# Output projection and routing moved into the attention pipeline's last steps, and the table of passes laid across partitions

**Profiler page.** One profiled execution on the slowest core, in us unless ns is written; L12 is line 12 of the kernel. 1 busy time (PEld: TensorE's weight loads), 2 busy tenths in 40 slices (PEclk: granted clock), 3 DMA queues, 4 the chain that ended last, 5 costly groups with the idle time before them and its releaser, 6 DMA issues. The chain is left out here.

```text
span 2792.5 us, 38817 instructions
## 1 busy us (share of the span) xinstructions
PE 2540.9 (91%) x11958; PEld 1946.5 (70%) x11959; DVE 1692.8 (61%) x2619; ACT 1327.3 (48%) x1806; POOL 269.5 (10%) x360
## 2 busy tenths in 40 slices
PE   6899999985992899999999999999999999994897
PEld 5566777764452677788787878798879988873343
DVE  6556543331246688777677766866776667663453
ACT  3344444431000666656666655655655566652121
POOL 1111010010022100000000000000000000001230
PEclk8999999975995899999999999999999999997898
DMA  3054414802342899966969876966966668574541
GB/s 118 8 196 136 136 54 136 279 8 95 107 99 79 315 348 367 346 227 238 325 221 351 312 259 221 362 219 217 337 250 220 218 229 325 208 267 151 199 144 53
DMA packets 323442, 585.04 MB, mean 210 GB/s; under 512 B 17416, under 2 KB 98824, under 8 KB 323312
## 3 DMA queue, kind: packets, MB, share of 16 engines
q1 hardware_dynamic: 296512, 498.40, 50.8%
q0 software_dynamic: 16192, 47.11, 5.1%
q10 hardware_dynamic: 10672, 38.67, 4.0%
HBM read 497.05 MB, written 87.08 MB: 209 GB/s over the span
## 5 line engine op out<-in xcount | busy, mean ns | idle before, releaser
L1563 DVE TENSOR_TENSOR e_lo<-e_raw,e_hi 128x2048 fp32r<-128x2048 f32 x346 | 790.5, 2286 | 178.5 <-ACT e_hi L1395 178.5
L1395 ACT ACTIVATE e_hi<-e_raw 128x2048 fp32r<-128x2048 f32 x346 | 658.6, 1911 | 173.5 <-PE e_prod L1333 91.3
L1293 PE MATMUL e_prod<-e_xT,e_hi 128*128 128x448 f32 x1456 | 486.7, 385 | 1.7 <-ACT e_y L1420 1.7
L1295 PE MATMUL e_prod<-e_xT,e_lo 128*128 128x224 f32 x1664 | 410.5, 267 | 0.0
L1271 PE MATMUL e_prod<-e_hi,e_xT 128*128 128x512 f32 x1216 | 397.5, 398 | 0.0
L1295 PEld LDWEIGHTS e_prod<-e_xT,e_lo 128*128 128x128 f32 x1664 | 326.2, 196 | 6.1 <-issue 2.1
L1293 PEld LDWEIGHTS e_prod<-e_xT,e_hi 128*128 128x128 f32 x1456 | 283.3, 195 | 22.3 <-ACT e_y L1420 4.9
L1271 PEld LDWEIGHTS e_prod<-e_hi,e_xT 128*128 128x128 f32 x1216 | 230.8, 190 | 55.0 <-issue 2.2
L1271 PE MATMUL e_prod<-e_lo,e_xT 128*128 128x512 f32 x608 | 242.2, 398 | 0.9 <-issue 0.9
L1333 PE MATMUL e_prod<-e_hi,e_act_hi 128*128 128x512 f32 x568 | 229.5, 404 | 0.0
L1333 PE MATMUL e_prod<-e_hi,e_act_lo 128*128 128x512 f32 x568 | 224.2, 395 | 0.0
(11 more groups left out here) (291 smaller groups left out, 3628.5 us busy)
## 6 DMA issues: line engine op xcount, KB each, us to landing
e_raw<-in_w_e_dram SPq DMA_DIRECT2D x384, 1024.0 KB, 9.5
scratch_y<-m_zeros SPq DMA_DIRECT2D x23, 2048.0 KB, 11.7
scratch_y<-e_y ACTq DMA_DIRECT2D x32, 512.0 KB, 8.2
m_w_raw<-in_w_in_dram SPq DMA_DIRECT2D x24, 512.0 KB, 4.4
scratch_y<-e_y ACTq DMA_DIRECT2D x13, 384.0 KB, 9.6
m_prob<-in_x_dram SPq DMA_DIRECT2D x8, 512.0 KB, 3.7
scratch_mix<-m_mix ACTq DMA_DIRECT2D x8, 512.0 KB, 4.4
c_w_out<-in_w_out_dram SPq DMA_DIRECT2D x4, 1024.0 KB, 7.9
```

Of the source, the lines that this page charges most:

```text
L1293: nc.tensor.matmul(out[:, :, 0:BR], w_hi[:, k, cols], xT[:, kk, :, :], start=kk == 0, stop=False)
L1295: ins = nc.tensor.matmul(out[:, 1, 0:BR], w_lo[:, k, cols], xT[:, kk, 0, :], start=False, stop=False)
L1395: nc.scalar.activation(hi[c % (AHEAD + 1)][:, :, :], raw[c % RAW][:, :, :], ACT.Copy).then_inc(s("hi"), 1)
L1563: nc.vector.tensor_tensor(lo[slot][:, :, :], raw[c % RAW][:, :, :], hi[slot][:, :, :].bitcast(F32), ALU.subtract).then_inc(s("lo"), 1)
```

**Starting point.**

| what | value |
|---|---|
| time, median of 3 runs | 2793.8 us (2791.93 to 2796.78) |
| profiled execution | 2794.19 us, its span 2792.5 us |
| TensorE busy | 2540.9 us (91%) |
| VectorE busy | 1692.8 us (61%) |
| ScalarE busy | 1327.3 us (48%) |
| GpSimd busy | 269.5 us (10%) |
| mean granted TensorE clock | 0.942 |

**Reference program.**

```python
mixed = jnp.concatenate([d_out.reshape(b, s, DIFF_WIDTH), f_out.reshape(b, s, FOX_WIDTH)], axis=-1)
h = h + mixed @ w_out                              # (1024, 1024) @ (1024, 1024)
xf = rms_norm(h, g_moe).reshape(n, d)
logits = xf @ w_router + b_router                  # 32 experts
top_vals, top_idx = lax.top_k(logits, TOP_K)       # TOP_K = 4
gates = jax.nn.softmax(top_vals, axis=-1)
...
dest = padded_starts[sorted_e] + (jnp.arange(a) - starts[sorted_e])   # rows sorted by expert
h = h + moe_experts(...)
```

**Change tried.** The route phase is gone. w_out is loaded in eight column groups in the first four steps of the last unit and split into rounded halves, into the tiles that held x for the input projections. From the sixth step of that unit on, one token block per step is read back, split and projected in rounded halves into the mixer's one projection bank, half a width at a time; one step later it is normalised and transposed, two steps later routed, three steps later counted, placed and scattered. The last unit's own output goes straight into the stage tile. Five of the 2 MB clears move between the stage loads. The table of passes is computed with one pass per partition, each partition over 32 experts, and brought to one partition by a matmul with ones. In the experts' phase the first two weight chunks are split ahead of the gathered tokens.

The core of the diff; the old route phase, which is removed whole with its table of passes, is printed above:

```diff
-    LAST_STEP = NG + 3
+    LAST_ATTENTION = NG + 3
+    LAST_UNIT = NG - NT
+    OUT = LAST_UNIT + 5
+    LAST_STEP = OUT + NT + 3
+    GROUPS = 3 * NU + D // P
...
+        stage = [v[0], qT[0][:, :].rearrange("p (a t) -> p a t", t=P)]
+        x_again = kT[0]
+        h1 = negc[0]
+        hn = [w_raw[j][:, :, :].rearrange("p a t -> p (a t)") for j in range(2)]
+        hT = mix[0][:, :].rearrange("p (a t) -> p a t", t=P)
+        big = qT[0][:, :].rearrange("p (a e) -> p a e", e=E_)
+        gates, dense = g["gates"], g["dense"]
...
+            if LAST_UNIT <= n_step < LAST_UNIT + 4:
+                return 3 * NU + 2 * st, 3 * NU + 2 * st + 1
...
+                if group >= 3 * NU:
+                    c0 = (group - 3 * NU) * P
+                    sp.wait_ge(s("w_lo"), group - 1)
+                    sp.dma_start(w_raw[group % 2][:, :, :],
+                                 dram["w_out"][0].rearrange("(k p) n -> p k n", p=P)[:, :, c0:c0 + P]
+                                 ).then_inc(s(f"w{group % 2}"), 16)
+                    return
...
-            for n in range(18, 23):
-                clear_rows(n)
-            for j in range(2):
-                sp.wait_ge(s(f"mix_out{j}"), 16 * NU // 2)
+            for group in range(3 * NU, GROUPS):
+                load_w(group)
+            for t in range(NT):
+                if t == 0:
+                    sp.wait_ge(s("mix_out0"), 16 * 4)
+                    sp.wait_ge(s("mix_out1"), 16 * 3)
+                    sp.wait_ge(s("o"), LAST_UNIT)
+                    sp.wait_ge(s("score0"), LAST_UNIT)
+                    sp.wait_ge(s("score1"), LAST_UNIT)
+                if t >= 2:
+                    sp.wait_ge(s("stage_lo"), t - 1)
+                sp.dma_start(stage[t % 2][:, 0:NU - 1, :],
+                             dram["mix"].rearrange("k p t -> p k t")[:, 0:NU - 1, t * P:(t + 1) * P]
+                             ).then_inc(s(f"stage{t % 2}"), 16)
+                if t:
+                    sp.wait_ge(s("h1"), 2 * t)
+                sp.dma_start(x_again[:, :], dram["x"][0, ds(t * P, P), :]).then_inc(s("x_again"), 16)
+                if t < 5:
+                    clear_rows(18 + t)
...
+                if group >= 3 * NU:
+                    c0 = (group - 3 * NU) * P
+                    act.wait_ge(s("projected"), 6 * NU)
+                    nc.scalar.activation(x_hi[:, :, c0:c0 + P], w_raw[group % 2][:, :, :], ACT.Copy).then_inc(s("w_hi"), 1)
+                    return
...
+            def high_stage(t):
+                act.wait_ge(s("mix"), LAST_UNIT + t + 1)
+                act.wait_ge(s(f"stage{t % 2}"), 16 * (t // 2) + 16)
+                if t >= 2:
+                    act.wait_ge(s("out"), 2 * t - 2)
+                nc.scalar.activation(w_hi[t % 2][:, :, :], stage[t % 2][:, :, :], ACT.Copy).then_inc(s("stage_hi"), 1)
+            def square_h(t):
+                act.wait_ge(s("h1"), 2 * t + 2)
+                if t >= 2:
+                    act.wait_ge(s(f"hn_out{t % 2}"), 16 * (t // 2))
+                    act.wait_ge(s("h_turned"), t - 1)
+                nc.scalar.activation(hn[t % 2], h1[t % 2][:, :], ACT.Square, accum_out=h_ssq[:, t % 2:t % 2 + 1]
+                                     ).then_inc(s("h_ssq"), 1)
+                act.dma_start(dram["h1"][ds(t * P, P), :], h1[t % 2][:, :]).then_inc(s(f"h1_out{t % 2}"), 16)
+            def store_hn(t):
+                act.wait_ge(s("hn"), t + 1)
+                act.dma_start(dram["hn"][ds(t * P, P), :], hn[t % 2]).then_inc(s(f"hn_out{t % 2}"), 16)
+            def copy_hT(t):
+                act.wait_ge(s("h_turned"), t + 1)
+                if t:
+                    act.wait_ge(s("routed"), t)
+                else:
+                    act.wait_ge(s("mix_out0"), 16 * 4)
+                nc.scalar.activation(hT, turned[:, :, :], ACT.Copy).then_inc(s("hT"), 1)
+            def gate(t):
+                act.wait_ge(s("neg_top"), t + 1)
+                nc.scalar.activation(gates[:, t * TOPK:(t + 1) * TOPK], top[:, 0:TOPK], ACT.Exp, bias=neg_top[:, 0:1],
+                                     accum_out=gsum[:, 0:1]).then_inc(s("gates"), 1)
...
+                if 0 <= n - OUT - 1 < NT:
+                    square_h(n - OUT - 1)
+                if 0 <= n - OUT + 1 < NT:
+                    high_stage(n - OUT + 1)
...
+                if 0 <= n - OUT - 1 < NT:
+                    store_hn(n - OUT - 1)
+                    copy_hT(n - OUT - 1)
+                if 0 <= n - OUT - 2 < NT:
+                    gate(n - OUT - 2)
...
+            def project_out(t, n):
+                if n:
+                    pe.wait_ge(s("h1"), 2 * t + 1)
+                else:
+                    pe.wait_ge(s("stage_lo"), t + 1)
+                    if t == 0:
+                        pe.wait_ge(s("w_lo"), GROUPS)
+                        bank_read(pe, 6 * NU - 1)
+                    else:
+                        pe.wait_ge(s("h1"), 2 * t)
+                    if t >= 3:
+                        pe.wait_ge(s("logits"), t - 2)
+                        if t > 3:
+                            pe.wait_ge(s("place_read"), t - 3)
+                for k in range(KD):
+                    for j, (a, w) in enumerate(((w_hi, x_hi), (w_hi, x_lo), (w_lo, x_hi))):
+                        ins = nc.tensor.matmul(proj[:, :], a[t % 2][:, k, :], w[:, k, n * HALF:(n + 1) * HALF],
+                                               start=k == 0 and j == 0, stop=k == KD - 1 and j == 2)
+                ins.then_inc(s("out"), 1)
+            def turn_h(t):
+                pe.wait_ge(s("hn"), t + 1)
+                pe.wait_ge(s("mix"), min(LAST_UNIT + t + 4, NG))
+                if t:
+                    pe.wait_ge(s("hT"), t)
+                for k in range(KD):
+                    ins = nc.tensor.transpose(turned[:, k, :], hn[t % 2][:, k * P:(k + 1) * P], ident[:, :])
+                ins.then_inc(s("h_turned"), 1)
+            def route(t):
+                pe.wait_ge(s("h1"), min(2 * t + 6, 2 * NT))
+                if t + 2 >= NT and t:
+                    pe.wait_ge(s("logits"), t)
+                    if t > 1:
+                        pe.wait_ge(s("place_read"), t - 1)
+                pe.wait_ge(s("hT"), t + 1)
+                for k in range(KD):
+                    ins = nc.tensor.matmul(proj[:, 0:E_], hT[:, k, :], w_r[:, k, :], start=k == 0, stop=k == KD - 1)
+                ins.then_inc(s("routed"), 1)
+            def count(t):
+                if t + 1 == NT:
+                    pe.wait_ge(s("logits"), NT)
+                    pe.wait_ge(s("place_read"), NT - 1)
+                pe.wait_ge(s("chosen"), t + 1)
+                pe.wait_ge(s("chosen_sum"), t + 1)
+                nc.tensor.matmul(proj[:, E_:2 * E_], earlier[:, :], chosen[:, :], start=True, stop=False)
+                nc.tensor.matmul(proj[:, E_:2 * E_], ones[:, :], chosen_sum[:, :], start=False, stop=True
+                                 ).then_inc(s("place"), 1)
...
+                if 0 <= n - OUT < NT:
+                    project_out(n - OUT, 0)
...
+                if 0 <= n - OUT < NT:
+                    project_out(n - OUT, 1)
+                if 0 <= n - OUT - 1 < NT:
+                    turn_h(n - OUT - 1)
+                if n == OUT + 2:
+                    pe.wait_ge(s("w_r"), 80)
+                    pe.wait_ge(s("ones"), 1)
+                if 0 <= n - OUT - 2 < NT:
+                    route(n - OUT - 2)
+                if 0 <= n - OUT - 3 < NT:
+                    count(n - OUT - 3)
+            pe.wait_ge(s("chosen_sum"), NT + 1)
+            pe.wait_ge(s("place_read"), NT)
+            nc.tensor.matmul(proj[:, 0:E_], ones[:, :], chosen_sum[:, :], start=True, stop=True).then_inc(s("place"), 1)
+            pe.wait_ge(s("spread"), 1)
+            nc.tensor.matmul(proj[:, 0:3 * NPASS], ones[0:NPASS, :], spread[0:NPASS, :, :].rearrange("p a n -> p (a n)"),
+                             start=True, stop=True).then_inc(s("tabled"), 1)
...
+            def low_stage(t):
+                dve.wait_ge(s("stage_hi"), t + 1)
+                if t >= 2:
+                    dve.wait_ge(s("out"), 2 * t - 2)
+                nc.vector.tensor_tensor(w_lo[t % 2][:, :, :], stage[t % 2][:, :, :], w_hi[t % 2][:, :, :].bitcast(F32),
+                                        ALU.subtract).then_inc(s("stage_lo"), 1)
+            def add_x(t, n):
+                dve.wait_ge(s("out"), 2 * t + n + 1)
+                if n == 0:
+                    dve.wait_ge(s("x_again"), 16 * t + 16)
+                    if t >= 2:
+                        dve.wait_ge(s(f"h1_out{t % 2}"), 16 * (t // 2))
+                    elif t == 0:
+                        dve.wait_ge(s("negc_d"), 24)
+                at = slice(n * HALF, (n + 1) * HALF)
+                nc.vector.tensor_tensor(h1[t % 2][:, at], proj[:, :], x_again[:, at], ALU.add).then_inc(s("h1"), 1)
+            def mean_h(t):
+                dve.wait_ge(s("h_ssq"), t + 1)
```

(164 more changed lines are left out.)

336 lines of the change are left out of this document (56 added, 280 removed).

**Outcome.** Change in run time: -1.1%.

The kernel after takes 2760.15 us, the median of four runs (2759.85 to 2764.91). Four runs of the kernel before, the three of the table and one more, have a median of 2795.29 us. The ratio is 0.9889, its 95% interval 0.9872 to 0.9906: 35 us less, outside the range that was forecast, on the fast side.

A forecast was written before the change was run, and what follows sets the result against it. The prediction took the old kernel as attention steps, a gap and projections run one after the other, then a serial VectorE chain; -78 and +72 us sum to -6, giving 2788 us, range 2766 to 2811.

The forecast's parts named there:

- two sums: Whole change: 78 us of old time goes and 72 us of new cost comes, a net -6 us.
- Rounded halves, +45 us: Output projection: 24 rounded products, 9.8 us a half, replace 16 fp32 instructions, 7 us; sixteen halves cost 45 us more.
- Attention beside the projections at full clock, -29 us: Last attention steps: their work at full clock beside a busy TensorE takes 27 us, 29 less.
- bank handoffs, +9 us: Projection halves, routing and count share one PSUM bank; halves wait for VectorE's addition, about 9 us more in all.
- the strongest way to the other side: New steps: ScalarE, held by a stage load behind a clear and by the gate, lengthens eight by 4 us; about 2820 us.
- The gap, -30 us: Between the last attention steps and the first projections: the gap goes, about 30 us less.
- Table with passes on partitions, -15 us: Chain from the counts to the table: 24.4 us becomes 10 with passes on partitions, 15 less.
- Tail to the counts, +12 us: From the last projection half to the counts: 26.4 us becomes 38, since blocks trail their projection by three steps; 12 more.
- Experts' weights split ahead of the tokens, -4 us: Experts' opening: splitting weights before x gives some 4 us.
- Split of w_out, +6 us: Splitting w_out, in steps of the last unit that were waiting anyway, costs 6 us.

**Why the prediction was wrong.**

The prediction was 2788 us, 2766 to 2811: two sums, 78 us gone and 72 us come, that nearly cancel. Measured is 2760.15 us, 35 less than the kernel before. The main cause of the gain is the phase boundary that is gone, with the 22.7 us in which TensorE waited for the route phase's first load. Loading w_out early in the old kernel shortened that wait to 13.1 us and gave 10 to 11 us of time; that the other 13.1 us went with the boundary is read from the traces. Next comes the shorter table, 24.4 to 9.9 us, of which the wait for the last scatter took half back. That these gains were not eaten up, as predicted, is due to the rounded products, which cost no more than the fp32 ones: with fp32 products in their place the new kernel took 2762.11 us.

The step that failed is the price of a rounded product.

- **Rounded halves, +45 us: the failed step.** The prediction took the mean duration of a rounded product in the old kernel's input projections, 0.41 us, times 24, and so 9.8 us for a half of a token block's projection, against 7.0 for the fp32 half. The fp32 half it had priced in another way, by 14 instructions that took 6.17 us in a row, 0.44 us each, where the mean duration of these instructions was 0.626. The products overlap: in the new kernel each lasts 0.39 us and starts 0.233 us after the one ahead of it. A half is 5.6 us, 1.4 less than fp32, and 16 halves are 22 us less, not 45 more. The old kernel's input projections had shown that distance too: their products started at 508.55, 508.78, 509.02 and 509.25 us. So the price of one in a row of many is here the distance between two starts, not the mean duration. The Trainium skill, "Trainium Kernel Development and Optimization", section Performance Expectations, says that busy time of matmuls is a bad measure of how close a kernel is to roofline, because they are pipelined; this trace agrees that they are, with 0.39 us of duration at 0.233 us from start to start. The Trainium skill, "FP8 and Floating Point Precision", section TensorE Precision Notes, gives four passes for a true fp32 product; the trace is in line with that, with 7.03 / 8 = 0.88 us for a fp32 product and 0.233 for a rounded one, 3.8 times. A run shows the step to be wrong: by the predicted price, the new kernel with its fp32 products put back would have taken up to 45 us less, and it took 2 us more. The run also shows that the cheaper half is not the gain.
- **Attention beside the projections at full clock, -29 us, and bank handoffs, +9 us.** The attention of the last steps was to take 29 us less beside a busy TensorE, and the one bank that all projections share was to cost 9 us of waiting. With the price corrected, these two and the products make -42 us (-29 - 22 + 9). Measured is -9.7 (200.1 us of attention and projections before, 190.4 after). The waits on the bank came as said, 5.9 us for VectorE's additions and 2.2 for its copies of the counts. The difference of 32 is mostly the 2 MB clears between the stage loads: ScalarE stood 11.30 us for a stage tile behind a clear, TensorE 7.00 us for ScalarE's copy of the attention weights, and the clock was 0.78 from 675 to 760 us. With the five clears put back to where they were, this stretch took 163.3 us, 27 less, and the kernel 2729.35 us, 31 less. The mechanism had been named, as the strongest way to the other side, at 32 us (8 steps of 4), but the sum held nothing for it; it did come, at about that size.
- **The gap, -30 us.** It was 22.7 us of waiting; the 7 us of work in that stretch stayed work.
- **Table with passes on partitions, -15 us.** Measured -14.5, between the two traces.
- **Tail to the counts, +12 us.** From the last projection to the counts. Measured +8.0: the last token block's three steps behind its projection are put, share and choose in line on VectorE, as said.
- **Experts' weights split ahead of the tokens, -4 us.** From the first weight load to the first product it takes 23.0 us before and 23.2 after. TensorE's last 6.3 us ahead of that product follow the turning of the gathered tokens in both; so the weights, split ahead of them in the new kernel, were not what came last. What fills the 6.3 us the profile does not name.
- **Split of w_out, +6 us.** Nothing of it is seen: the last unit's sixth step starts 1.7 us earlier than before, and with the five clears back in their old place 0.6 us earlier.
- **Not foreseen: the end of the last scatter, +7 us.** The wait for the last scatter of the experts' lists had lain under the old table's 24.4 us. Without the last block's scatter the kernel took 2754.45 us, and the first load of the experts followed 1.7 us after the table's end, not 8.7.

So two misses of opposite sign met: 67 us too much for the products (45 + 22), and some 40 us too little for what waits behind the clears and the scatter. What remains of their difference is the error of 28 us. That it is no larger is luck: with the price of the products alone put right, the same sum gives 2721 us, 39 too low.

**What to carry to other kernels.**

Price an instruction that runs in a row by the distance between starts in the timeline; the mean duration of a group overlaps its neighbours (here 0.39 us, at 0.233 from start to start). When a stage is moved into a pipeline, look at what the same queue carries ahead of its loads: a large transfer without a deadline belongs where nothing waits behind it, and here that was worth some 28 to 31 us, nearly as much as the whole change. When a serial chain is made shorter, ask which completion it was covering.

**What the runs showed of the hardware.**

The last four indirect scatters of the new kernel, one entry from each of 128 partitions, were issued 1.26 us apart and landed 7.9, 9.3, 10.5 and 11.5 us after their issue, so each some 2.5 us behind the one ahead of it. They move next to nothing, and yet the opening of the experts' phase waits for them: without them the experts' first product came 7.4 us sooner behind the table (27.3, not 34.7).

After a wait of 3 us TensorE's clock was at half. In the pure projection steps of the new kernel TensorE waits that long twice (2.95 and 2.96 us) for VectorE's addition ahead of the second half. The first of the two, in the timeline of TensorE:

```profile
777.09 0.39 PE L705 MATMUL m_proj<-m_x_hi,m_w_lo 128*128 128x512 f32 x1
780.43 0.69 PE L705 MATMUL m_proj<-m_x_hi,m_w_hi 128*128 128x512 f32 x1 [2.95 <-DVE m_negc L944]
780.92 0.63 PE L705 MATMUL m_proj<-m_x_lo,m_w_hi 128*128 128x512 f32 x1
...
783.91 0.43 PE L705 MATMUL m_proj<-m_x_hi,m_w_lo 128*128 128x512 f32 x1
784.18 0.39 PE L705 MATMUL m_proj<-m_x_hi,m_w_hi 128*128 128x512 f32 x1
```

The granted clock was 1.00 (2.4 GHz) from 771.7 to 777.3 us and 0.51 (1.2 GHz) from 780.5 to 783.0. The first eight products behind the wait started 0.43 us apart, the later ones 0.233, so that the half took some 7.2 us (780.43 to 787.68) where the one ahead of the wait took 5.7. The wait cost 2.95 us and its aftermath 1.6 more. Behind the second wait the first products still started 0.34 and 0.23 us apart and the next ones 0.43; that half took 7.2 us too (800.38 to 807.62).
